# Re-ordered row scaling, third-tile rows and the stores' wait; row c spread by TensorE, last but one block's statistics on ScalarE

## Chip, cores and metric

One Trainium2 chip, eight NeuronCores, one program on all of them, no communication between cores. A core has its own half of one of the four sequences: 4096 tokens, as 32 blocks of 128, and one block ahead of them (the halo for attention and pooling). The metric is the device time of the slowest core in microseconds, the median of the runs.

## What is computed

One decoder layer with adaLN conditioning, on x (4, 8192, 1024) and c (4, 1024), all float32 in HBM:

```
mod = (silu(c) @ w_ada + b_ada)              # 9 rows of 1024: shift, scale, gate for each sub-layer
h = LN(x) * (1 + sc1) + sh1;  x = LN1(alpha*x + 0.5*g1*(silu(h@Wg1) * (h@Wu1)) @ Wd1)
h = LN(x) * (1 + sc2) + sh2;  x = LN2(alpha*x + g2*(concat(window attention(h), pooling(h)) @ w_out))
h = LN(x) * (1 + sc3) + sh3;  x = LN3(alpha*x + 0.5*g3*(silu(h@Wg2) * (h@Wu2)) @ Wd2)
```

Attention has 8 query and 2 key heads of 64, a causal window of 128 with a sink; pooling has four windows (2, 4, 8, 16). The feed-forward width is 2816, 22 chunks of 128.

## The kernel before, in words

A small planner in Python writes each engine's instruction list. `P.op(engine, fn, reads, writes)` appends an instruction to one engine's queue, and works out from the buffers which semaphores it must wait for. Each engine executes its queue in order, so the place at which an operation is appended decides what it stands behind. PSUM banks come from `bk.get` and `bk.free`, 128x1024 float32 row buffers from a ring of five (`xs`), bf16 row buffers from a ring of three (`nr`).

Work that has to run beside the matmuls stands in Python generators in three lanes (`post`, `pre`, `w`). `tick(n)` (line 316) advances each lane by n steps; a step ends at a `yield`. In `ffn` two ticks follow each chunk's gate and up matmuls, and some more stand between the down matmuls.

The order of the work:

- Start (lines 945 to 1010). SyncE issues the load of row c, broadcast to 128 partitions (`crow`, line 948), then four x blocks, then sixteen tiles of w_ada transposed (`adaT`); ScalarE issues three small loads. ScalarE takes Silu of `crow`; VectorE takes the rows' statistics and then the product of each adaT tile with `crow` summed along the row (line 984), which gives a column of shift or scale. ScalarE applies the two to the transposed rows (line 992), and TensorE runs the first two chunks as they come (line 1000). A cast load of a weight page by GpSimd waits for the fourteenth adaT tile.
- `ffn(0, ...)`: nine tiles of tokens, six of four blocks and three of three. Of each tile first 22 chunks: `gateup` (line 651, 16 matmuls), Silu on ScalarE (line 658), product on VectorE (line 659). Then the down matmuls of each block (`down_mm`, line 667), gate (`gated`, line 679), residual (line 683), and a `post_gen` generator in lane `post` that normalizes the block (lines 613 to 641), stores it and its second normalization.
- The rows of the next tile come from `pre_act` (lines 573 to 609) on ScalarE: mean (583, 584), squares (587), the power -1/2 on GpSimd (589, 591), then the row's product (595) and the normalization (597), and a store issued by ScalarE. Between them stand `yield`s. Ahead of a tile's down matmuls a loop (738 to 740) ticks until all rows of the next tile are stored; after the first down half `load_hT` fetches them transposed. The first tile's own output is finished by `first_gate` in lane `w` during the second tile; the adaT products for the rest (`mods`) run in lane `w` from the third tile on.
- Mixer (loop from line 1142 on, one iteration for each of the 32 blocks): statistics of the previous block (`mix_stats`), scores of block n+2 (`scores`, line 853, exponential in line 857), part of the projections of the next tile (`proj`: `k` and `q` by `proj_qk`, line 813, `v` by `proj_v`, line 832, with ScalarE's eviction in line 836), `attend(n + 1, post, mid)`, the rest of the projections, `mix_out`. `attend` calls `post` between ScalarE's Exp (904) and VectorE's last product (907), and `post` is `mix_norm` of the previous block: VectorE's pass (920), ScalarE's row scaling (922), GpSimd's addition (923), the store and the freeing of the buffer. The list `plan` gives iterations i = 2 and 3 of each tile two v projections each, i = 0 the k projection, i = 0 and 1 the q projections.
- `ffn(1, ...)`: eight tiles of four blocks. In the last tile the last block is done by `last_block` (773 to 805): columns in three groups of matmuls (784), each with its gate product (788), residual (790) and statistics (793), then variance, Ln and Exp on ScalarE (797, 798), two passes on VectorE (799, 803), and two stores by SyncE. The block before it goes through `post_gen` as all others: statistics (478), power on GpSimd (483), two passes (620, 623), a store issued by GpSimd (491).
- End: a `nop` on GpSimd (line 1208) waits for all output stores; then the block's end (line 1209) drains each engine and joins them.

## Time and profile before

| | us |
|---|---|
| median of 3 runs | 2271.4 (2270.81 to 2284.31) |
| the profiled execution | 2295.0 |
| its span, first to last instruction, slowest core (7) | 2293.5 |
| spans of the cores 0 to 6 | 2265.0, 2269.3, 2269.0, 2265.6, 2269.1, 2270.0, 2290.2 |

The page of a profile is written for the slowest core. Its rows name an instruction by its line in kernel.py, its engine, and its output and inputs. "Idle before" is how long the engine stood still ahead of an instruction, and the arrow names what ended that. A wait is what a row says; whether it costs time depends on whether the engine is the one that the end waits for. The profile's times are in us from the first instruction of the core that is asked for, so the same instruction stands at different times on different cores.

### The profile page before, as it was taken

The page shows a single profiled execution, that of the slowest core. Times are in us where ns is not written, and L with a number is a line of the kernel's source. Part 1 is how long each engine was busy: PE and PEld are TensorE (multiplying, and loading weights), DVE is VectorE, ACT ScalarE, POOL GpSimd, SP SyncE. Part 2 cuts the span into 40 slices and gives each one's busy share as a digit, 9 for nine tenths or more (in the row PEclk, how much of TensorE's full clock was granted, in tenths as well). Part 3 has the DMA queues.
Part 4 walks back from the last instruction along what each step waited for, and adds up shares of the span by engine and source line. Part 5 has one row for each costly group of instructions (what it writes and reads, how often), then busy time and mean ns, then how long its engine had stood idle before and what let it go on. Part 6 is the DMA issues. An engine that isn't in the chain of part 4 may idle for free.

```text
span 2293.5 us, 31962 instructions; the slowest of 8 cores (2265.0 to 2293.5 us)
## 1 busy us (share of the span) xinstructions
PE 2222.8 (97%) x10954; PEld 1040.7 (45%) x10954; DVE 1192.5 (52%) x1863; ACT 662.6 (29%) x1024; POOL 362.2 (16%) x455
## 2 busy tenths in 40 slices
PE   3999899999999999999999999999999999999996
PEld 1444344444444555554444444444444444444443
DVE  5214763737373743646877764635353535353525
ACT  3111324141413223126667672111111111111110
POOL 3000220201010201102443432001010101010101
PEclk8889999999999999999999999999999999999998
DMA  9972454444443432563796667403030303030300
GB/s 238 189 143 83 147 156 130 139 128 130 137 145 105 142 93 75 139 158 96 188 252 168 161 158 169 125 31 120 28 120 28 120 28 120 29 120 28 111 1 37
DMA packets 165551, 270.31 MB, mean 118 GB/s; under 512 B 102480, under 2 KB 102608, under 8 KB 165264
## 3 DMA queue, kind: packets, MB, share of 16 engines
q1 hardware_dynamic: 130896, 157.03, 24.9%
q0 software_dynamic: 26432, 97.27, 16.8%
q10 hardware_dynamic: 8064, 13.97, 1.6%
q8 instruction: 90, 1.47, 0.3%
q14 instruction: 69, 0.57, 0.1%
HBM read 207.40 MB, written 74.46 MB: 123 GB/s over the span
## 4 chain that ended last, share of the span: by engine, by line
PE 92%; DVE 2%; DMA 2%; issue 2%; SPq 1%; ACT 1%; POOL 0%; DVEq 0%; ACTq 0%; POOLq 0%
PE ps L651 51%; PE ps L667 27%; PE ps L935 5%; PE ps L832 3%; PE ps L813 3%; DMA t_W<-adaT 1%; SPq L351 1%; PE ps L873 1%; PE ps L853 1%; DVE t_stt L478 1%; PE ps L880 1%; DMA t_n<-x_c 0%; POOL t_rs L483 0%; PE ps L890 0%; DMA t_W<-wgu 0%
## 5 line engine op out<-in xcount | busy, mean ns | idle before, releaser
L651 PE MATMUL ps<-t_hT,t_W 128*128 128x512 bf16 (+1 forms) x5952 | 1252.7, 373 | 8.2 <-DVE t_aT L659 5.9
L651 PEld LDWEIGHTS ps<-t_hT,t_W 128*128 128x128 bf16 x5952 | 586.0, 99 | 672.4 <-issue 73.2
L667 PE MATMUL ps<-t_W,t_aT 128*128 128x512 bf16 x2816 | 619.6, 383 | 2.6 <-ACT t_n L583 2.6
L659 DVE TENSOR_TENSOR t_aT<-ps,t_sg 128x512 bf16<-128x512 f32 (+1 forms) x374 | 248.4, 666 | 671.4 <-ACT t_sg L658 668.8
L658 ACT ACTIVATE t_sg<-ps 128x512 bf16<-128x512 f32 (+1 forms) x374 | 215.9, 578 | 1255.2 <-PE ps L651 1121.1
L667 PEld LDWEIGHTS ps<-t_W,t_aT 128*128 128x128 bf16 x2816 | 277.2, 98 | 340.5 <-issue 29.8
L483 POOL TENSOR_TENSOR t_rs<-t_rs,t_mhalf 128x1 f32<-128x1 f32 x169 | 152.9, 905 | 1377.7 <-DVE t_rs L482 1377.6
L478 DVE BATCH_NORM_STATS2 t_stt<-t_xs 128x6 f32<-128x512 f32 x322 | 222.3, 691 | 23.1 <-DVE t_xs L938 0.9
L679 DVE TENSOR_TENSOR ps<-ps,t_gate 128x512 f32<-128x512 f32 x120 | 83.6, 697 | 211.5 <-PE ps L667 211.3
L510 ACT ACTIVATE t_hT<-t_hT,t_msc 128x512 bf16<-128x512 bf16 (+1 forms) x132 | 93.3, 782 | 83.9 <-DMA t_hT<-scr_n 83.9
L935 PE MATMUL ps<-t_W,t_aT 128*128 128x512 bf16 x512 | 115.7, 379 | 0.0
L923 POOL TENSOR_TENSOR t_xs<-t_xs,t_gate 128x1024 f32<-128x1024 f32 x32 | 75.2, 2351 | 118.9 <-ACT t_xs L922 118.9
L620 DVE SCALAR_TENSOR_TENSOR t_xs<-t_xs,t_mv,t_lng 128x1024 f32<-128x1024 f32 x64 | 83.5, 1305 | 7.2 <-DVE t_rs L482 0.8
L623 DVE SCALAR_TENSOR_TENSOR t_xs<-t_xs,t_rs,t_lnb 128x1024 f32<-128x1024 f32 x64 | 83.4, 1303 | 4.3 <-POOL t_rs L483 3.1
L683 DVE TENSOR_TENSOR t_xs<-ps,t_xs 128x1024 f32<-128x1024 f32 x60 | 73.5, 1225 | 10.7 <-DVE ps L679 10.7
L935 PEld LDWEIGHTS ps<-t_W,t_aT 128*128 128x128 bf16 x512 | 49.8, 98 | 56.5
L487 DVE TENSOR_SCALAR t_n<-t_xs,t_mv,t_rs 128x1024 bf16<-128x1024 f32 x61 | 49.9, 819 | 34.7 <-POOL t_rs L483 34.3
L857 ACT ACTIVATE t_aT<-ps 128x1024 bf16<-128x1024 f32 x60 | 58.0, 1019 | 18.0 <-PE ps L853 18.0
L938 DVE TENSOR_TENSOR t_xs<-ps,t_xs 128x1024 f32<-128x1024 f32 x32 | 39.2, 1224 | 38.7 <-PE ps L935 38.5
L385 DVE SCALAR_TENSOR_TENSOR t_xs<-t_xs,t_crow 128x1024 f32<-128x1024 f32 x48 | 58.4, 1216 | 0.3 <-issue 0.3
L491 POOL DMA_DIRECT2D scr_x<-t_xs x65 | 37.9, 584 | 104.1 <-DVE t_xs L623 74.1
L481 DVE BATCH_NORM_AGGREGATE t_mv<-t_stt 128x2 f32<-128x12 f32 x169 | 35.0, 207 | 14.1 <-DVE t_stt L478 0.5
(141 smaller groups left out, 1100.3 us busy)
## 6 DMA issues: line engine op xcount, KB each, us to landing
t_xs<-scr_x SPq DMA_DIRECT2D x92, 512.0 KB, 4.4
scr_x<-t_xs POOLq DMA_DIRECT2D x65, 512.0 KB, 3.5
t_xs<-x_c SPq DMA_DIRECT2D x61, 512.0 KB, 4.7
t_xs<-adaT SPq DMA_DIRECT2D x48, 512.0 KB, 4.4
t_W<-wgu POOLq DMA_DIRECT2D x44, 512.0 KB, 10.1
out_c<-t_xs POOLq DMA_DIRECT2D x31, 512.0 KB, 2.9
scr_n<-t_n ACTq DMA_DIRECT2D x53, 256.0 KB, 2.3
t_W<-wdn POOLq DMA_DIRECT2D x22, 512.0 KB, 45.2
```

Source lines behind the costliest of these rows:

```text
L478: P.op("dve", lambda e, h=h: e.bn_stats(out=stt[:, s, h, :], in_=src[:, h * 512:(h + 1) * 512]), reads=[B_src], writes=[B_st[s]])
L483: P.op("pool", lambda e: e.tensor_tensor(out=rs[:, s, 1:2], in0=rs[:, s, 0:1], in1=mhalf[:], op=ALU.pow), reads=[B_st[s], B_ones], writes= ...
L510: P.op("act", lambda e, v=v, sc=sc, sh=sh: e.activation(out=v, in_=v, func=AF.Identity, scale=sc, bias=sh), reads=rd, writes=[B_H[hb][kc]])
L620: P.op("dve", lambda e: e.scalar_tensor_tensor(out=r[:], in0=r[:], scalar=mv[:, s, 0:1], in1=lg[:], op0=ALU.subtract, op1=ALU.mult), reads ...
L623: P.op("dve", lambda e: e.scalar_tensor_tensor(out=r[:], in0=r[:], scalar=rs[:, s, 1:2], in1=lb[:], op0=ALU.mult, op1=ALU.add), reads=[B, ...
L651: ins = e.matmul(ps[:, b + gu, 0:T], lhsT=W[:, o:o + 128], rhs=hT[:, kc, 0:T], start=(kc == 0), stop=(kc == 7))
L658: P.op("act", lambda e: e.activation(out=sgt[:, i, 0:T], in_=ps[:, b, 0:T], func=AF.Silu), reads=bp(b), writes=[B_sg[i]])
L659: P.op("dve", lambda e: e.tensor_tensor(out=aT[:, fc, 0:T], in0=ps[:, b + 1, 0:T], in1=sgt[:, i, 0:T], op=ALU.mult), reads=bp(b + 1) + [B_ ...
L667: ins = e.matmul(ps[:, bank, :], lhsT=aT[:, fc, b * 128:(b + 1) * 128], rhs=W[:, o:o + 512], start=(fc == 0), stop=(fc == NFC - 1))
L679: P.op("dve", lambda e: e.tensor_tensor(out=ps[:, bank, :], in0=ps[:, bank, :], in1=gate[:, h * 512:(h + 1) * 512], op=ALU.mult), reads=bp ...
L923: P.op("pool", lambda e: e.tensor_tensor(out=r[:], in0=r[:], in1=lb[:], op=ALU.add), reads=[B, Bb], writes=[B])
L935: ins = e.matmul(ps[:, b + h, :], lhsT=l, rhs=wo_v[:, c, h * 512:(h + 1) * 512], start=(c == 0), stop=(c == 7))
```

## The change

Six things are done together.

1. Row c is loaded to one partition (into `lng0`), and TensorE spreads it to 128 partitions by two matmuls with a row of ones; Silu reads the result from PSUM.
2. `pre_act` gets `rest`, further steps between the power and its use; it is 2 for the third tile's rows (made during the second tile). For that tile the loop that ticks until the rows are stored stands behind the first down half instead of before it.
3. In the seventh tile one tick follows each of the first six chunks, not two.
4. `mix_norm` is split. `mix_store` (row scaling, addition, store) stands behind the second part of the projections in iterations i = 2 and 3 of the first seven tiles, else where it was.
5. The last but one block takes its sums on ScalarE (`post_tail`), and its second pass lies between the first gate product and residual of the last block.
6. The output stores of the last four blocks are issued by SyncE with semaphores of their own, and the final `nop` with the waits for all stores is SyncE's.

```diff
-        def pre_act(blks, done):
+        def pre_act(blks, done, rest=0):
...
-                yield
-                yield
+                for _ in range(2 + rest):
+                    yield
...
+        def post_tail(k, blk):
+            r, B = xs_t[k], xs.B[k]
+            lg, Bg, _, lb, Bb, _ = LNP[2]
+            k2 = take(xs)
+            y, By = xs_t[k2], xs.B[k2]
+            P.op("act", lambda e: e.activation(out=small[:, 0:1], in_=small[:, 4:5], func=AF.Exp), reads=[B_const], writes=[B_const])
+            P.op("act", lambda e: e.activation(out=n_t[0], in_=r[:], func=AF.Identity, accum_out=ss[:, 0, 0:1]), reads=[B], writes=[nr.B[0], B_ss[0]])
+            P.op("act", lambda e: e.activation(out=ss[:, 0, 0:1], in_=ss[:, 0, 0:1], func=AF.Copy, scale=-1.0 / D), reads=[B_ss[0]], writes=[B_ss[0]])
+            P.op("dve", lambda e: e.scalar_tensor_tensor(out=y[:], in0=r[:], scalar=ss[:, 0, 0:1], in1=lg[:], op0=ALU.add, op1=ALU.mult),
+                 reads=[B, B_ss[0], Bg], writes=[By])
+            P.op("act", lambda e: e.activation(out=n_t[0], in_=r[:], func=AF.Square, bias=ss[:, 0, 0:1], accum_out=ss[:, 1, 0:1]),
+                 reads=[B, B_ss[0]], writes=[nr.B[0], B_ss[1]])
+            P.op("dve", lambda e: e.tensor_scalar(out=ss[:, 1, 0:1], in0=ss[:, 1, 0:1], scalar1=1.0 / D, scalar2=EPS_POST, op0=ALU.mult, op1=ALU.add),
+                 reads=[B_ss[1]], writes=[B_ss[1]])
+            P.op("act", lambda e: e.activation(out=ss[:, 1, 1:2], in_=ss[:, 1, 0:1], func=AF.Ln), reads=[B_ss[1]], writes=[B_ss[1]])
+            P.op("act", lambda e: e.activation(out=ss[:, 1, 1:2], in_=ss[:, 1, 1:2], func=AF.Exp, scale=-0.5), reads=[B_ss[1]], writes=[B_ss[1]])
+            yield
+            P.op("dve", lambda e: e.scalar_tensor_tensor(out=y[:], in0=y[:], scalar=ss[:, 1, 1:2], in1=lb[:], op0=ALU.mult, op1=ALU.add),
+                 reads=[By, B_ss[1], Bb], writes=[By])
+            outs.append(P.op("sp", lambda e: e.dma_start(out=out_c[blk], in_=y[:]), reads=[By], dma=s_out[blk % 4]))
...
-                store(out_c[blk], B_none, xs, k)
-                outs.append((xs.st[k], P.dcnt[xs.st[k]]))
+                if blk >= NOWN - 4:
+                    outs.append(P.op("sp", lambda e: e.dma_start(out=out_c[blk], in_=r[:]), reads=[B], dma=s_out[blk % 4]))
+                else:
+                    store(out_c[blk], B_none, xs, k)
+                    outs.append((xs.st[k], P.dcnt[xs.st[k]]))
...
-            lanes["post"].append(post_gen(f, k, blk))
+            if f == 0 or blk != NOWN - 2:
+                lanes["post"].append(post_gen(f, k, blk))
...
-                            lanes["pre"].append(pre_act(tiles[t + 1], ready))
+                            lanes["pre"].append(pre_act(tiles[t + 1], ready, 2 if t == 1 else 0))
...
-                    tick(2)
+                    tick(1 if f == 0 and t == 6 and fc < 6 else 2)
...
-                if not last:
-                    while len(ready) < len(tiles[t + 1]):
-                        tick()
+                while not (last or f == 0 and t == 1) and len(ready) < len(tiles[t + 1]):
+                    tick()
...
                     if b == 0 and not last:
+                        while len(ready) < len(tiles[t + 1]):
+                            tick()
                         load_hT(2 * f, tiles[t + 1], 0)
...
-                    last_block(xk[nb], nb, blks[nb])
+                    last_block(xk[nb], nb, blks[nb], post_tail(xk[nb - 1], blks[nb - 1]))
...
+        def last_block(k, b, blk, tail):
             finish_lane("post")
+            next(tail)
...
+                for _ in tail:
+                    pass
...
-            P.op("act", lambda e: e.activation(out=small[:, 0:1], in_=small[:, 4:5], func=AF.Exp), reads=[B_const], writes=[B_const])
...
-        def mix_norm(k, s, n):
+        def mix_norm(k, s):
...
+        def mix_store(k, s, n):
+            r, B = xs_t[k], xs.B[k]
+            lb, Bb = LNP[1][3], LNP[1][4]
...
-        load(crow[:], c_row.partition_broadcast(128), B_crow, s_crow)
+        load(lng0[0:1, :], c_row, B_lng, s_lng)
...
-        P.op("act", lambda e: e.activation(out=crow[:], in_=crow[:], func=AF.Silu), reads=[B_crow], writes=[B_crow])
+        P.op("dve", lambda e: e.memset(lnb0[0:1, 0:128], 1.0), writes=[B_lnb])
...
+        cb = bk.get(2)
+
+        def spread(e):
+            for h in range(2):
+                ins = e.matmul(ps[:, cb + h, :], lhsT=lnb0[0:1, 0:128], rhs=lng0[0:1, h * 512:(h + 1) * 512], start=True, stop=True)
+            return ins
+        P.op("pe", spread, reads=[B_lng, B_lnb], writes=bp(cb, 2))
+        P.op("act", lambda e: e.activation(out=crow[:], in_=pair(cb), func=AF.Silu), reads=bp(cb, 2), writes=[B_crow])
+        bk.free(cb, 2)
...
+            behind = i >= 2 and t < 7
...
+                def post(p=prev, s=s, behind=behind):
+                    mix_norm(p[0], s)
+                    if not behind:
+                        mix_store(p[0], s, p[1])
...
             proj(hb, nb, pb)
+            if behind:
+                mix_store(prev[0], s, prev[1])
...
-        P.op("pool", lambda e: e.nop(), waits=outs)
+        P.op("sp", lambda e: e.nop(), waits=outs)
```

## Rows read from the trace of the kernel before

**Rows 1.** The page, part 1: busy us (share of the span), instructions

```profile
PE 2222.8 (97%) x10954; PEld 1040.7 (45%) x10954; DVE 1192.5 (52%) x1863; ACT 662.6 (29%) x1024; POOL 362.2 (16%) x455
```

**Rows 2.** All cores: us from first to last instruction, granted TensorE clock

```profile
core 2: 2269.0 us, clock 0.993
...
core 5: 2270.0 us, clock 0.991
...
core 7: 2293.5 us, clock 0.980
```

**Rows 3.** Core 5, waits of TensorE: us in total, times, longest

```profile
PE ps L568 <- ACT t_aT L972: 23.9, 1, 23.9
...
PE ps L651 <- DVE t_aT L659: 5.9, 5, 1.7
PE ps L813 <- ACT t_W L836: 4.6, 6, 0.8
PE ps L651 <- DVE t_mv L481: 2.6, 3, 1.6
...
PE ps L667 <- ACT t_n L583: 2.6, 1, 2.6
...
PE ps L832 <- ACT t_W L836: 0.9, 2, 0.4
```

**Rows 4.** Core 5, DMA, 40 slices of 0 to 20 us; us to landing

```profile
GB/s 0 0 0 0 106 189 165 256 174 82 200 291 347 329 395 260 319 351 327 373 324 346 320 320 352 410 303 369 303 328 393 377 369 385 320 238 287 352 287 270
...
t_crow<-c_row SPq DMA_DIRECT2D x1, 512.0 KB, 6.0
```

**Rows 5.** Core 5, timeline: start us, us, instruction [idle before <-releaser]

```profile
43.73 1.23 DVE L984 SCALAR_TENSOR_TENSOR t_W<-t_W,t_crow 128x1024 f32<-128x1024 f32 x1 [0.59 <-DMA t_W<-adaT]
```

**Rows 6.** Core 5, timeline, ScalarE in the second tile

```profile
242.65 0.29 ACT L595 ACTIVATE t_ss<-t_ss 128x1 f32<-128x1 f32 x1 [5.26 <-POOL t_ss L591]
...
244.86 0.60 ACT L658 ACTIVATE t_sg<-ps 128x512 bf16<-128x512 f32 x1 [0.58 <-ACT t_n L597]
```

**Rows 7.** Cores 2, 5, windows: busy PE, PEld, DVE, ACT, POOL, clock, DMA

```profile
240.00:250.00 10.00, 7.40 (x36) 3.17 (x34) 4.10 (x9) 5.52 (x10) 2.68 (x6) 1.00 0.48 164
...
240.00:250.00 10.00, 7.40 (x28) 2.85 (x26) 3.83 (x8) 5.83 (x12) 3.06 (x6) 0.83 0.48 148
```

**Rows 8.** Core 5, timeline, TensorE in the seventh tile

```profile
762.03 2.76 PE L651 MATMUL ps<-t_hT,t_W 128*128 128x384 bf16 x16 [1.73 <-DVE t_aT L659]
```

**Rows 9.** Core 5, timeline, the mixer at block 23

```profile
1277.34 1.15 ACT L922 ACTIVATE t_xs<-t_xs,t_rs 128x1024 f32<-128x1024 f32 x1 [0.22 <-DVE t_xs L920]
...
1277.70 0.76 PE L853 MATMUL ps<-t_W 64*128 64x512 bf16 x4
...
1278.39 0.68 ACT L836 ACTIVATE t_W<-ps 128x640 bf16<-128x640 f32 x1
```

**Rows 10.** Core 5, timeline, the last blocks

```profile
2236.99 1.59 POOL L483 TENSOR_TENSOR t_rs<-t_rs,t_mhalf 128x1 f32<-128x1 f32 x1 [5.33 <-DVE t_rs L482]
...
2241.74 11.70 PE L784 MATMUL ps<-t_W,t_aT 128*128 128x512 bf16 x66
...
2244.21 1.49 DVE L478 BATCH_NORM_STATS2 t_stt<-t_xs 128x6 f32<-128x512 f32 x2
...
2249.39 0.69 DVE L788 TENSOR_TENSOR ps<-ps,t_gate 128x512 f32<-128x512 f32 x1
```

**Rows 11.** Core 5, groups by line of ScalarE: xcount, busy us, mean ns

```profile
L587 ACT ACTIVATE t_n<-t_xs,t_ss 128x1024 bf16<-128x1024 f32 x25 | 28.6, 1143 | 0.7
...
L794 ACT ACT_TABLE_LOAD x1 | 1.3, 1283 | 0.0
```

**Rows 12.** Core 5, line 1209: duration ns min/median/max, first and last start

```profile
L1209 POOLq DRAIN  x1: 8799/8799/8799, 2260.9 to 2260.9; - x1
```

**Rows 13.** Cores 7, 5, windows, columns as rows 7

```profile
54.00:198.00 144.00, 144.00 (x571) 60.79 (x570) 31.00 (x53) 20.12 (x30) 8.90 (x17) 0.81 0.76 142
...
250.00:2240.00 1990.00, 1979.82 (x9929) 934.80 (x9927) 1063.24 (x1634) 602.18 (x926) 320.55 (x385) 1.00 0.42 112
```

More of the change, by code:

```diff
@@ L609, in pre_act @@
                 yield from norm()
+        def post_tail(k, blk):
[18 more added lines that the diff above has]
+            outs.append(P.op("sp", lambda e: e.dma_start(out=out_c[blk], in_=y[:]), reads=[By], dma=s_out[blk % 4]))
         outs = []
+        s_out = [P.sem(f"d_out{i}") for i in range(4)]
         def post_gen(f, k, blk):
@@ L770, in ffn @@
                 if f == 1 and last:
-                    last_block(xk[nb], nb, blks[nb])
-        def last_block(k, b, blk):
+                    last_block(xk[nb], nb, blks[nb], post_tail(xk[nb - 1], blks[nb - 1]))
+        def last_block(k, b, blk, tail):
             finish_lane("post")
+            next(tail)
             b0, b1 = bk.get(2), bk.get(2)
@@ L915, in mix_stats @@
             return s
-        def mix_norm(k, s, n):
+        def mix_norm(k, s):
             r, B = xs_t[k], xs.B[k]
-            lg, Bg, _, lb, Bb, _ = LNP[1]
+            lg, Bg = LNP[1][:2]
             P.op("dve", lambda e: e.scalar_tensor_tensor(out=r[:], in0=r[:], scalar=mv[:, s, 0:1], in1=lg[:], op0=ALU.subtract, op1=ALU.mult),
                  reads=[B, B_st[s], Bg], writes=[B])
+        def mix_store(k, s, n):
+            r, B = xs_t[k], xs.B[k]
+            lb, Bb = LNP[1][3], LNP[1][4]
             P.op("act", lambda e: e.activation(out=r[:], in_=r[:], func=AF.Copy, scale=rs[:, s, 1:2]), reads=[B, B_rs[s]], writes=[B])
@@ L1158, in build_program @@
                 more_g()
-            post = (lambda p=prev, s=s: mix_norm(p[0], s, p[1])) if prev is not None else None
+            behind = i >= 2 and t < 7
+            post = None
+            if prev is not None:
+                def post(p=prev, s=s, behind=behind):
+                    mix_norm(p[0], s)
+                    if not behind:
+                        mix_store(p[0], s, p[1])
             if n + 1 < NOWN:
@@ L1202, in build_program @@
         s = mix_stats(prev[0])
-        mix_norm(prev[0], s, prev[1])
+        mix_norm(prev[0], s)
+        mix_store(prev[0], s, prev[1])
         load_gate(2, gate[:], B_gate, s_gate)
```

## The prediction

> **What bounds the kernel now.** I read the page's busy shares first: TensorE is busy for 97% of the span [rows 1], so nothing can be won that isn't a wait of TensorE, the start, or the end. Second, the cores: the profiled execution took 2295.0 us because cores 6 and 7 ran their first 198 us at a granted clock of 0.81; the slowest core that did not is core 5 with 2270.0 us [rows 2, 13]. Its span plus the 1.5 us that lie around the profiled span (2295.0 less 2293.5) is 2271.5 us, and the median of the runs is 2271.4, so I sum on core 5 and take that as the time of an ordinary execution. Third, TensorE's waits on core 5 [rows 3]: apart from the start they are few and small, about 17 us in all. Fourth, the end: the instructions of the block's last line, where GpSimd holds a DRAIN of 8.80 us after everything else has stopped [rows 12].
>
> **Row c by TensorE.** Removed: a 512 KB broadcast transfer, first in SyncE's queue. Added: a 4 KB one, a small memset, two fp32 matmuls, and a Silu that reads PSUM. The transfer stood ahead of the four x tiles and sixteen adaT tiles; the DMA engines then run at some 320 to 370 GB/s [rows 4], so 0.524 MB less is 0.524/0.35 = 1.5 us. Bounds: crow needed 6.0 us from issue to landing in the slow first microseconds (100 to 250 GB/s), so up to 2.7 us; and below, 0.8 us, as a part may go into TensorE's half clock just after it. The chain that starts TensorE is fed by adaT: VectorE's product with adaT still waits for a landing at 43.73 us, and all that follows it up to the first full gate matmuls is its chain [rows 5]. I take 1.5 us, the steady rate, to which most of the landings belong. The matmuls have no row: between one 128x512 bf16 matmul's 0.4 us and some 2 us each; they lie in the 23.9 us in which TensorE waits anyway [rows 3] and cost nothing; without that cover, 1 to 4 us. Silu is ready before VectorE has finished its row statistics, as now.
>
> In the DMA: Bandwidth & Descriptors page of the Trainium skill, section Bandwidth, the ceiling is 436 GB/s; by that the transfer is worth 1.2 us and the sum 0.3 us less. The trace's slices lie below it.
>
> **Third tile's rows.** These rows are made while the second tile runs. On core 5 TensorE waits 2.6 us before the first down matmul of that second tile [rows 3]. Read upwards: ACT's small row product waited 5.26 us for GpSimd's power, which stood behind other GpSimd work, and only at 244.86 came the Silu (20th of 22) that the matmul needs [rows 6]. With two more steps between the power and its use, and every row's power, scale and step counted through the lane, the second row block's scale comes after the Silu of the 21st chunk, not before the 20th. That Silu can then run once VectorE frees its buffer, near 240, and VectorE's product ends near 243.4, before TensorE's last gate matmul (243.9). So the whole 2.6 us goes. Late next is the 22nd Silu, now behind that scale: it ends near 247.5, and its chunk is wanted at 243.9 + 20 x 0.216 = 248.2, so it fits by some tenths. The tick loop that moves behind the first down matmuls gives ACT's remaining rows no earlier or later place against the last Silu; its stores and the transpose loads have 30 us of cover. Bounds: 1.0 (the 22nd Silu slips) to 2.8. The VectorE waits of this tile (some 5 of the 8.5 us on L659 and L481) [rows 3] stay: VectorE has the same work. A clock dip goes with this gap on some cores: core 5 was at 0.83 in 240 to 250 us, core 2, with the same gap, at 1.00 [rows 7]: 1.7 us that only some cores had. Core 2 ended at 2269.0, so for the slowest core this is worth at most 1.0; I leave it out of the sum.
>
> **Seventh tile's ticks.** One tick in place of two in its first six chunks removes no work. The tile of 384 columns needs a bank each 2.6 us, while VectorE finishes two row blocks; TensorE waits 1.73 us [rows 8] and, in the next chunk, 0.5. Three ticks fewer stand ahead of the product that frees the bank, some 1.3 us each, so it is 4 us earlier; the rest is done in chunks 6 to 9, where VectorE lags by about 0.6 us a chunk with banks to spare. 2.1 of 2.2 us go; bounds 0.5 and 2.2. The adaT products lose six ticks, and had ended with 140 us in hand.
>
> **Mixer: scaling behind the v projection.** Six times TensorE waits 0.77 us before the k projection for ACT's eviction L836, and twice 0.45 us before a v projection: 4.6 + 0.9 [rows 3]. L922 (1.15 us) runs just before L836, whose matmuls are long done [rows 9]. Swapped, L836 starts 1.05 us sooner (1278.39 less 1277.34), ends near 1278.0, and the bank is free before TensorE is (the scores L853 end at 1278.46). L922 ends where L836 ended, so the exponentials behind both start as before; the GpSimd addition and the store run 0.7 us later, and SyncE's next x1 load into that buffer has an iteration of 10 us as cover. Gain 5.5; bounds 2 (the exponentials, now first on ACT's queue, hold the next bank) and 5.5.
>
> **Tail.** The last block but one loses its two statistics (1.49), aggregate, GpSimd power and the wait for it [rows 10], and gets two ACT passes (L587: 1.14) [rows 11]. On core 5: residual ends 2244.1, ACT's mean 2245.8, VectorE's first pass 2247.1, squares and variance 2247.5, gate product of the last block 2248.3, second pass (waits for Exp, 2248.1) 2249.6, so the residual of the last block starts near 2249.6, now 2250.25: 0.7 us. Bounds: -1.9, if Square costs two table loads of 1.28 [rows 11], and 0.8. On core 5 that run's last matmuls ended only at 2253.44 (66 in 11.70 us, a lower clock), which would hide it [rows 10]; on the cores at full clock it does not.
>
> Of the table: the ScalarE: Activation LUTs page of the Trainium skill, Table sets, has the cheap functions in every set as filler. Here Square and Identity run between Silus with no load, so the trace agrees for Silu's set; none shows it for Ln and Exp. A switch costs 2.66 us by that page, two of them would make the tail 4.6 us longer than in my sum.
>
> **Stores' wait.** The waits for all output stores move from GpSimd to SyncE, the last four blocks' stores with them. Now GpSimd waits for the last landing, then DRAINs for 8.80 us, and only then the other engines are released [rows 12]. After the change GpSimd's last instruction is the power of the block before the last but one, ended at 2238.6 [rows 10], so its DRAIN ends by 2248, twelve before the last landing. From the last landing to the end remain SyncE's nop, its DRAIN and the release: 0.5 in place of 9.2. Gain 8.7; bounds 0 and 8.8. Three stores more on SyncE: their waits stand ahead of no load that is wanted within microseconds, apart from the last block's, which has 10.
>
> **Sum.** 1.5 + 2.6 + 2.1 + 5.5 + 0.7 + 8.7 = 21.1. 2271.4 - 21.1 = 2250.3 us.
>
> **Rivals.**
> A: more comes than I count. The slow first transfers give 2.7 instead of 1.5, the clock dip goes (1.0), and the shorter start or VectorE's looser tile give 1 to 2: 2250.3 - 3.7 = about 2246.6. For: crow's own landing was slow, and the dip follows the gap. Against: core 2 had no dip. 0.25.
> B: the mixer's wait is replaced by another (ACT has the same work), and the third tile gives half: 2250.3 + 3.5 + 1.3 = 2255.1. Against: ACT idles several us in each iteration. 0.17.
> C: the DRAIN doesn't move: if it takes what it takes because the core ends and not because GpSimd does, the change doesn't do what it says: 2250.3 + 8.7 = 2259.0. For: its length is 8.80 with nothing running [rows 12]. Against: other engines' DRAINs come as each ends. 0.07.
> D, slower: the clock. Cores 6 and 7 got 0.81 for 144 us [rows 13] and ended 20 to 23.5 us after core 5 [rows 2]. If matmuls at 5 us and a denser TensorE make this the common state of the slowest core, the time is 2250.3 + 23.5 = 2273.8, slower than before. It decides once a stretch of over 130 us at 0.81 is in every execution. Against: one run of three was above 2272. 0.04.
>
> The page TensorE: Matmul & The Clock Gate of the Trainium skill (Seeing it yourself) has all of a die at 13/16 once three of its cores are dense. Here core 5 held 1.00 from 250 to 2240 us [rows 13], with all eight dense: the trace differs, and D is a matter of one early stretch.
>
> **Chances.** Forecast 0.47, A 0.25, B 0.17, C 0.07, D 0.04. A measurement tells about 1% (22.7 us) from no change, so faster by over 1% is below 2248.7: A nearly whole, and a quarter of the forecast's own spread of 2 us: 0.34. Slower by over 1% (above 2294.1) needs D and more: 0.02. Range 2245.0 to 2257.5, which leaves out C, D and the ends.
>
> **What would show it.** Right: GpSimd's DRAIN near 2240 to 2250 and under 1 us from the last landing to the end; no wait of the k projection for L836's successor; none of 2.6 before the second tile's down matmuls; the adaT landings 1.5 us earlier; TensorE not waiting in the seventh tile; no table load between the tail's Square and Ln. Wrong: the DRAIN starting last, a new wait of TensorE on ACT's exponentials or on VectorE in the mixer, or an early stretch at 0.81 on all cores.

## The result, and the profile after

The changed kernel takes 0.9954 of the time of the kernel before (95% interval 0.9935 to 0.9972), some 10.5 us less than its 2271.4. The forecast was 2250.3, which is 21.1 less; half of it came, and the time lies above the forecast's range. Of both kernels some executions ran several per cent longer, with the cores of one die at a lower clock, and the ratios of this document leave them out. The profiled execution took 2261.8 us. Its cores, which answer to [rows 2]:

```profile
core 0: 2245.5 us, clock 0.996
core 1: 2254.1 us, clock 0.994
...
core 3: 2253.0 us, clock 0.993
core 4: 2260.0 us, clock 0.993
core 5: 2244.5 us, clock 0.995
...
core 7: 2250.7 us, clock 0.996
```

Cores 0 and 5 are where the forecast wanted the slowest one (2250.3 less 1.5 is 2248.8), and better. The other six are 5 to 16 us behind them, and the time of a run is that of its slowest core. So the question is what the six do that the two don't. A table of stages answers it: from TensorE's rows of each core, the first matmul of a stage to the first of the next, the median over the eight cores (lowest and highest where they differ by over 1 us; the last matmul by its start):

```
stage, us                               before               changed            forecast of the difference
start to first full gate matmul         51.6 (50.4-52.6)     49.3 (48.3-50.3)   -1.5
second tile, gate and up                83.8 (80.6-86.1)     80.4 (78.1-81.6)   -2.6
second tile, down                       39.4 (38.0-39.7)     38.0               (clock, left out)
third to sixth tile                     455.8                455.8              0
seventh tile, gate and up               59.7                 57.2               -2.1
ninth tile, gate and up                 64.1                 70.6 (65.8-75.6)   0
its down matmuls, and the mixer         339.1                335.7              -5.5
FFN2                                    932.1                932.1              0
last matmul to the end                  18.6                 8.7                -9.4
```

Every part of the change did what it was forecast to do or more, except the mixer, and one stage that the prediction doesn't name at all lost 1.7 to 11.5 us: the ninth tile, which is FFN1's last. TensorE's waits on core 4, the slowest, show where (in total, times, longest):

```profile
PE ps L462 <- DMA t_xs<-w_out: 9.8, 1, 9.8
...
PE ps L882 <- DVE t_aT L936: 2.3, 2, 1.2
...
PE ps L842 <- DVE t_aT L936: 0.9, 1, 0.9
PE ps L692 <- ACT t_ss L595: 0.9, 1, 0.9
```

The waits of 4.6, 0.9 and 2.6 us of [rows 3] are gone, or nearly. New is the first row: L462 is a small fp32 product of wmixT with w_out, made by the generator `fold_out` in the ninth tile. The gate matmuls stand behind it in TensorE's queue and wait too, and VectorE and ScalarE run dry. The windows of core 4 (columns as [rows 7]) have the price:

```profile
928.00:942.00 14.00, 11.29 (x70) 6.57 (x68) 4.77 (x11) 2.95 (x6) 1.13 (x2) 0.99 1.02 206
942.00:952.00 10.00, 2.96 (x4) 1.32 (x5) 0.00 (x0) 0.00 (x0) 0.00 (x0) 0.50 0.92 199
```

No engine but TensorE computes anything in 942 to 952, and the granted clock is 0.50, half speed. Who is late? The timeline of core 4 in the tile (it begins at 907.9) answers; here are GpSimd's and SyncE's DMA issues (start, us, instruction):

```profile
918.25 0.58 POOL L491 DMA_DIRECT2D scr_n<-t_n  x1 [1.55 <-DVE t_n L487]
...
920.91 6.17 SPq L498 DMA_TRANSPOSE t_n<-scr_n  x2
...
927.28 0.50 SPq L351 DMA_DIRECT2D t_xs<-scr_g  x1
...
927.93 0.33 SPq L351 DMA_DIRECT2D t_xs<-wmixT  x1
...
928.36 1.62 SPq L351 DMA_DIRECT2D t_xs<-w_out  x3
...
928.82 0.55 POOL L1107 DMA_DIRECT2D t_W<-w_in  x1 [0.23 <-issue]
```

And the same of the kernel before, core 5 (the tile begins at 915.9):

```profile
915.83 5.34 SPq L498 DMA_TRANSPOSE t_n<-scr_n  x2
921.38 0.40 SPq L351 DMA_DIRECT2D t_xs<-scr_g  x1
921.93 0.33 SPq L351 DMA_DIRECT2D t_xs<-wmixT  x1
...
922.36 13.73 SPq L351 DMA_DIRECT2D t_xs<-w_out  x3
...
926.18 0.58 POOL L491 DMA_DIRECT2D scr_n<-t_n  x1 [1.55 <-DVE t_n L487]
...
937.01 0.55 POOL L1065 DMA_DIRECT2D t_W<-w_in  x1 [0.24 <-PE ps L651]
```

Before, SyncE issued its transposed load with the tile's start, and the first load of w_out 6.5 us behind it. Now the transposed load is issued 13.0 us behind the start, 2.7 us after GpSimd's store of block 28's normalized rows (the first row), and the first w_out load 20.4 (18.0 to 19.5 on the other cores). GpSimd's cast of w_in (2.5 MB) keeps its place, 20.9 (21.1 before). Issue and landing of each load, put together from the trace's DMA issues and the counts of their semaphores (us behind the tile's start; the last three columns are when TensorE begins the L462 products of the first three loads):

```
                            1st w_out      2nd            3rd            w_in cast      L462 begins
before, core 5              6.5 -> 14.8    14.7 -> 18.5   19.9 -> 25.0   21.2 -> 43.2   31.2  35.5  42.4
changed, core 5             18.0 -> 25.1   18.6 -> 30.0   19.6 -> 44.3   20.9 -> 44.1   31.2  35.5  44.7
changed, core 1             18.0 -> 26.9   18.6 -> 32.6   19.8 -> 47.0   20.9 -> 45.9   31.2  35.5  47.3
changed, core 4             20.4 -> 40.8   20.9 -> 45.1   21.4 -> 46.3   20.9 -> 44.2   41.1  47.0  53.9
```

On four of the cores the third load is the one to look at. It is issued at the same 19.7 us or so in both kernels, a microsecond before the cast. Before, the two ahead of it had landed, and it took 5.1 us. Now scr_g, wmixT and three loads of w_out (2.3 MB) are issued within 3 us; the third is still behind the others when the cast begins, and lands when the cast is done, 23 to 28 us after its issue. TensorE wants it at 42.4 and starts 0.3 to 0.4 us after the landing, on cores where the waits name VectorE's L507 too. On cores 3, 6 and 7 the second load is late already: wanted at 35.5, it lands at 39.5 to 42.3. On core 4 SyncE was 2.4 us later still, and its three loads landed between 3.4 us before and 2.1 us behind the cast's end.

Why does the transposed load wait for block 28? In `g_hook0` that load takes one row buffer by name, n[2], where the normalized rows take the buffer that has been free longest. With the third-tile part the buffers are handed out in another order from block 3 on; the rows of the third tile hold theirs two steps longer, which I take for the reason (that part's two edits were not tried apart). The semaphores of the stores show the order:

```
normalized rows of block   3   4   5   6   7  ...  27  28  29
buffer, before             2   0   1   2   0        2   0   1
buffer, changed            0   2   1   0   2        0   2   1
```

0 and 2 have changed places, and nothing puts them back. Block 28 now sits in n[2] when the load wants it. The theory, then: a label, a hold on SyncE, the w_out loads in a bunch on top of the cast, TensorE's wait, the clock. Rivals: a denser TensorE is slowed by the chip there whatever the buffer (rival D of the prediction, in another place); or the ticks taken from the seventh tile push work into the ninth.

### The profile page after: what moved, and what is told of

Its sections match the earlier page's. It is cut to its first block, busy times and chain, and to the rows that moved or that the text cites. A ratio compares the mean times of both kernels' runs of the same rounds, so it can differ in the third digit from the quotient of the medians.

```text
span 2260.0 us, 31981 instructions; the slowest of 8 cores (2244.5 to 2260.0 us)
## 1 busy us (share of the span) xinstructions
PE 2202.9 (97%) x10958; PEld 1036.6 (46%) x10958; DVE 1193.4 (53%) x1861; ACT 663.5 (29%) x1031; POOL 359.9 (16%) x451
## 4 chain that ended last, share of the span: by engine, by line
PE 90%; DVE 3%; DMA 3%; issue 2%; SPq 1%; ACT 1%; POOL 0%; DVEq 0%; ACTq 0%; POOLq 0%
PE ps L676 51%; PE ps L692 27%; PE ps L968 4%; PE ps L842 3%; PE ps L861 3%; DMA t_W<-adaT 1%; DMA t_xs<-w_out 1%; SPq L351 1%; DVE t_stt L478 1%; PE ps L902 1%; PE ps L882 1%; PE ps L909 0%; PE ps L462 0%; PE ps L919 0%; DMA t_W<-wgu 0%
## 5 line engine op out<-in xcount | busy, mean ns | idle before, releaser
L676 PE MATMUL ps<-t_hT,t_W 128*128 128x512 bf16 (+1 forms) x5952 | 1235.8, 370 | 5.7 <-DVE t_aT L684 4.2
L692 PE MATMUL ps<-t_W,t_aT 128*128 128x512 bf16 x2816 | 611.4, 379 | 0.9 <-ACT t_ss L595 0.9
L968 PE MATMUL ps<-t_W,t_aT 128*128 128x512 bf16 x512 | 115.7, 379 | 0.0
```

Source lines behind the costliest of these rows:

```text
L676: ins = e.matmul(ps[:, b + gu, 0:T], lhsT=W[:, o:o + 128], rhs=hT[:, kc, 0:T], start=(kc == 0), stop=(kc == 7))
L692: ins = e.matmul(ps[:, bank, :], lhsT=aT[:, fc, b * 128:(b + 1) * 128], rhs=W[:, o:o + 512], start=(fc == 0), stop=(fc == NFC - 1))
L968: ins = e.matmul(ps[:, b + h, :], lhsT=l, rhs=wo_v[:, c, h * 512:(h + 1) * 512], start=(c == 0), stop=(c == 7))
```

## Experiments on the lost half

**The changed kernel, label put right.** No instruction added or moved, only the buffer:

```diff
                 if fc == 0:
                     finish_lane("w")
                     load_ln(1, (0,))
+                    nr.free.remove(2)
+                    nr.free.append(2)
```

> The changed kernel with one thing else: at the start of the ninth tile of FFN1 the row buffer n[2] goes to the end of the free list, so the normalized rows of block 28 go to n[1] and not to n[2]. No instruction is added, removed or moved; only the buffer differs. Theory (the label of the buffer): SyncE's first transposed load of the ninth tile no longer waits for block 28's store out of the same buffer, so the loads of w_out behind it are issued some 12 us earlier, before the w_in cast and not with it. The ninth tile's gate and up part goes from 65.8 to 75.6 us (by core) back to 64.1 us on every core, TensorE waits nowhere before the fold's matmuls (L462 of the changed kernel), the clock holds 1.00 there, and the slowest core ends 6 to 10 us sooner: ratio to the kernel before 0.989 to 0.992, against 0.9954 of the changed kernel. Rival 1 (the clock: a denser TensorE is what the chip slows there): the stage stays at 66 to 76 us with its dips, ratio 0.995. Rival 2 (the ticks taken from the seventh tile shift the work of the later tiles): the same, ratio 0.995.

Measured: ratio 0.9891 (0.9867 to 0.9915), median 2250.1 us. The stage takes 64.1 to 64.3 us on all cores, no wait at L462, no clock below 1.00 there, cores from 2244.4 to 2248.4. Core 4's first w_out load is issued before the tile begins, and the median to landing is 5.0:

```profile
900.81 22.88 SPq L351 DMA_DIRECT2D t_xs<-w_out  x3
```

```profile
t_xs<-w_out SPq DMA_DIRECT2D x8, 512.0 KB, 5.0
```

Both rivals fall: TensorE does the same work here in less time than in the changed kernel, and the seventh tile's ticks are as in the changed one. It is also the version that beats both kernels.

**The kernel before, label put wrong.** The mirror image: `nr.free.appendleft(2)` in place of `append(2)`. Every engine's queue is the kernel before's, instruction by instruction.

> The kernel before, with one thing else: at the start of the ninth tile n[2] goes to the head of the free list, so block 28's rows go to n[2]. The order of instructions on every engine is that of the kernel before, to the last one. Theory (label): the transposed load on SyncE waits for block 28's store, the w_out loads are issued some 10 us later, and the ninth tile's gate and up part goes from 64.1 us to between 66 and 76 us by core: slower than the kernel before by 5 to 10 us, ratio 1.002 to 1.0045. Rivals 1 and 2: nothing changes, ratio 1.000 within 0.001, and the stage stays at 64.1 us.

Measured: 1.0045 (1.0026 to 1.0064), at the expectation's upper end. The stage takes 64.4 to 81.8 us, median 70.3, a wider spread than the 66 to 76 expected. The worst is core 2, whose first three w_out loads took 25.0 us (median) to land:

```profile
PE ps L462 <- DMA t_xs<-w_out: 14.8, 1, 14.8
```

A label alone, with no other edit, costs 10 us (6 to 15 by the interval). A larger dose, n[2] for block 29, whose rows are stored some 10 us later, was not measured.

**The third-tile part alone on the kernel before.**

```diff
-        def pre_act(blks, done):
+        def pre_act(blks, done, rest=0):
...
-                yield
-                yield
+                for _ in range(2 + rest):
+                    yield
...
-                            lanes["pre"].append(pre_act(tiles[t + 1], ready))
+                            lanes["pre"].append(pre_act(tiles[t + 1], ready, 2 if t == 1 else 0))
...
-                if not last:
-                    while len(ready) < len(tiles[t + 1]):
-                        tick()
+                while not (last or f == 0 and t == 1) and len(ready) < len(tiles[t + 1]):
+                    tick()
...
                     if b == 0 and not last:
+                        while len(ready) < len(tiles[t + 1]):
+                            tick()
```

> The kernel before with the change's third-tile part alone (two more steps between GpSimd's power and ACT's use of it in the second tile, and the loop that waits for the rows moved behind the first down matmuls). Theory: this part alone hands the buffers out in the other order from block 3 on, and so brings both its gain (2.6 us of TensorE's wait before the second tile's down matmuls, and the clock dip after it) and the loss in the ninth tile (2 to 11 us by core): slowest core slower by 3 to 8 us than before, ratio 1.001 to 1.0035. Rival 1 (clock from a denser TensorE overall): TensorE is hardly denser here, so no loss, ratio 0.9985. Rival 2 (the seventh tile's ticks): they are as before, so no loss, ratio 0.9985.

Measured: 1.0027 (1.0009 to 1.0045): slower than before. Second tile 80.2 and 38.0 us in place of 83.8 and 39.4, so the gain is there; ninth tile 70.4 (64.3 to 73.4), so the loss is too. Block 3's rows go to n[0]. The cause sits in this part alone; the ticks of the seventh tile are untouched here.

**The cast later in the program.** In the changed kernel `if fc == 6:` became `if fc == 12:` for the w_in cast.

> The changed kernel with GpSimd's w_in cast (2.5 MB) issued at chunk 12 of the ninth tile in place of chunk 6, some 17 us later; the buffer stays n[2], so SyncE's loads are as late as in the changed kernel. If the collision of the w_out loads with the cast makes the loss: the w_out loads land in 6 to 8 us in place of up to 20, TensorE waits at most 2 us before the fold, and the stage is 64 to 66 us on all cores, ratio 0.990 to 0.992. If lateness alone makes it (the loads stand 12 us later than they should, cast or no cast): half or more of the loss stays, ratio 0.993 to 0.996. If the cast then lands too late for the block behind it, a new wait stands near the first projections.

Measured: 0.9929 (0.9896 to 0.9962), stage 66.5 to 75.9 us. But the edit did nothing: on all eight cores the cast was issued 20.9 us behind the tile's start, as in the changed kernel. No GpSimd instruction stands between chunks 6 and 12, so its queue is the same. The run tells nothing of the cast; it is a second sample of the changed kernel, and its interval takes that one in.

**Four kernels on plain loads.** The 48 transposed loads became plain ones of as many bytes, same queue and waits; the transposition of the rows is left out. This also tells whether the transposed load itself is at fault.

```diff
-                P.op("sp", lambda e, q=q: e.dma_start_transpose(out=H[hb][:, 4 * q:4 * q + 4, 0:nb * 128], in_=src[:, q * 512:(q + 1) * 512]),
+                P.op("sp", lambda e, q=q: e.dma_start(out=H[hb][:, 4 * q:4 * q + 4, 0:nb * 128], in_=part(q)),
```

(`part(q)` is the same columns of the same blocks, untransposed; for tiles of three blocks, the first block's 384 columns four times.)

> The kernel before with each of its 48 transposed loads of the normalized rows replaced by a plain load of as many bytes into the same tile, on the same queue, with the same waits; the transposition of the rows is left out, so later matmuls work on rows that are not transposed. It is the base for the three kernels beside it. Expected: the same stages as before where the loads have cover (tiles 3 to 9), the ninth tile's gate and up part 64.1 us, ratio 0.998 to 1.002. If a plain load is much slower or faster from issue to landing, the first projections of the mixer show it.

> The changed kernel with the same plain loads (the transposition of the rows left out). Theory: a plain load waits for block 28's store out of n[2] just as the transposed one did, so the ninth tile's gate and up part again takes 65 to 76 us, and the kernel stands 0.994 to 0.997 to the plain kernel before. Rival (it is the transposed load itself that hinders the transfers beside it): the stage is back at 64.1 us and the ratio is 0.989 to 0.991.

Measured: the kernel before with plain loads 0.9999 (0.9981 to 1.0017), ninth tile 64.1; the changed one 0.9941 (0.9923 to 0.9960), ninth tile 69.9 (65.9 to 71.7). Both behave as with transposed loads in the ninth tile, and the rival falls. (The ratios of all plain kernels are to the kernel before itself.)

On that base, the held load behind the first three of w_out on SyncE's queue (the block `if fc == 4:` of `g_hook0`, which takes n[2] and calls `load_hT`, at `if fc == 11:`; block 28 stays in n[2]):

> As the changed kernel with plain loads (transposition left out), block 28 still in n[2], but the load of those rows moved on SyncE's queue from chunk 4 to chunk 11 of the ninth tile, behind the loads of scr_g and wmixT and the first three of w_out. Theory (what costs is that the w_out loads stand behind the held load): the first w_out load is issued 1 to 7 us behind the tile's start, the stage takes 64.1 us on all cores, 0.988 to 0.991 to the kernel before. Rival (the buffer or the rows made from it come late): a wait at the modulation of chunk 14 or in the projections, 0.993 or more.

Measured: 0.9904 (0.9883 to 0.9925), ninth tile 64.1 to 64.3 on all cores; the first w_out load of core 2 is issued 2.9 us before the tile begins. What counts is not the buffer but what stands behind its load. And the cast held back, this time by a wait:

```diff
-                if fc == 6:
+                if fc == 12:
+                    P.op("pool", lambda e: e.nop(), reads=[B_aT[12]])
                     P.op("pool", lambda e: e.dma_start(out=W[:, 0:5 * PG], in_=w_in_d), writes=B_page[0:5], dma=s_page[0])
```

> As the changed kernel with plain loads (transposition left out), with a wait on GpSimd's queue ahead of the w_in cast for VectorE's product of chunk 12 of the ninth tile: the cast is issued 36 to 38 us behind the tile's start in place of 20.9. (To move it in the program alone had left it at 20.9, since nothing stood between on GpSimd's queue.) SyncE's loads are as late as in the changed kernel. If lateness alone makes the loss, the wait before the fold is 1 to 5 us on each core and the stage takes 66 to 71 us. If the collision of w_out with the cast makes most of it, the stage takes 64 to 66 us on every core and the w_out loads land in 6 to 8 us. A cast that lands too late would show as a wait of TensorE for w_in behind the ninth tile.

Measured: 0.9909 (0.9889 to 0.9928), ninth tile 64.1 to 66.5, median 64.4. SyncE's loads are as late and as bunched as in the changed kernel, yet no core waits at L462. Core 2 of the changed kernel with plain loads first, and then of this one:

```profile
926.45 19.33 SPq L351 DMA_DIRECT2D t_xs<-w_out  x5
...
928.84 0.54 POOL L1115 DMA_DIRECT2D t_W<-w_in  x1 [0.23 <-issue]
...
955.25 3.75 PE L462 MATMUL ps<-t_xs 128*128 128x512 f32 x4 [4.69 <-DVE t_n L515]
```

```profile
928.06 19.21 SPq L351 DMA_DIRECT2D t_xs<-w_out  x5
...
940.66 1.88 PE L462 MATMUL ps<-t_xs 128*128 128x512 f32 x4
...
947.51 0.54 POOL L1116 DMA_DIRECT2D t_W<-w_in  x1 [17.41 <-PE ps L462]
```

Landings on these cores, worked out as above: the third load 20.1 -> 46.9 with the cast at 20.9 -> 46.7, and 19.8 -> 30.2 with the cast at 38.0 -> 61.3. So neither cause is enough alone: bunched loads without the cast land 12 us before they are wanted, the cast with loads spread out costs nothing (the kernel before), and both together cost 1.7 to 11.5 us. The 2.3 us that core 2 still loses are the same collision one step on. The sixth w_out load is issued at 44.4, lands at 64.2, 2.9 us behind the held cast, and VectorE waits for it with the products of the last chunks behind it in its queue; TensorE's first down matmul waits for these:

```profile
973.83 1.23 DVE L455 TENSOR_TENSOR t_W<-t_xs 128x1024 bf16<-128x1024 f32 x1 [6.58 <-DMA t_xs<-w_out]
...
976.00 4.26 PE L700 MATMUL ps<-t_W,t_aT 128*128 128x512 bf16 x19 [2.31 <-DVE t_aT L692]
```

## Experiments on the sizes of the terms

All four are the kernel before with plain loads (transposition of the rows left out) and one part of the change; the edits are those of the diff above. The stages are set against those of the plain kernel before. The ratios are to the kernel before itself and come out larger than the stages (for the mixer 5 to 11 us against 3.8). Of the runs that the ratios use, that kernel has one core over 8 us behind the median of its cores in 10 of 47; the plain kernels without the loss in the ninth tile have none in 34. So the sizes below are those of the stages.

> The plain-load kernel before (transposition of the rows left out) with the stores' wait alone: it stands on SyncE in place of GpSimd, and the last four blocks' stores are issued by SyncE. Forecast's term: GpSimd's DRAIN starts near 2240 us and is over before the last landing, so TensorE's last matmul to the end takes 18.6 less 8.7 = 9.9 us, ratio to the kernel before 0.996. If the tail's statistics are worth nothing or cost, the stretch falls to the changed kernel's 8.7 or below. Rival C (the DRAIN doesn't move): the stretch stays at 18.6 us, ratio 1.000.

Measured: last matmul to end 9.8 us in place of 18.8 in the profiled execution (the timed runs gave no ratio): 9.0 for a forecast of 8.7, or 8.8 against the 18.6 of the kernel before. Rival C falls. Core 5's DRAINs (duration in ns, start) of the whole changed kernel show it, to be read beside [rows 12]:

```profile
L1260 POOLq DRAIN  x1: 10194/10194/10194, 2221.9 to 2221.9; - x1
...
L1260 SPq DRAIN  x1: 7/7/7, 2244.2 to 2244.2; - x1
```

GpSimd's DRAIN is over at 2232.1, twelve us before the end.

> As the one before (plain loads, transposition left out, stores' wait on SyncE), with the change's tail as well: the last block but one's statistics on ScalarE. Forecast's term: 0.7 us less than the stores alone (bounds: 1.9 more to 0.8 less), so 8.7 to 9.2 us from TensorE's last matmul to the end. The changed kernel has 8.7. If ScalarE's Square between Silu and Ln costs two table loads, the stretch is over 11 us.

Measured: 8.7 us, so the tail's statistics are worth 1.1 for a forecast of 0.7; ratio 0.9943 (0.9920 to 0.9966). The changed kernel's core 5, ScalarE and VectorE at the end:

```profile
2228.81 1.06 ACT L617 ACTIVATE t_n<-t_xs 128x1024 bf16<-128x1024 f32 x1 [28.52 <-DVE t_xs L708]
...
2230.34 1.15 ACT L621 ACTIVATE t_n<-t_xs,t_ss 128x1024 bf16<-128x1024 f32 x1
...
2231.94 0.20 ACT L625 ACTIVATE t_ss<-t_ss 128x1 f32<-128x1 f32 x1 [0.35 <-DVE t_ss L623]
2232.23 0.20 ACT L626 ACTIVATE t_ss<-t_ss 128x1 f32<-128x1 f32 x1
```

Identity, Square, Ln and Exp stand 0.1 to 0.4 us apart, with no table load between them: the 1.28 us load [rows 11] is now ahead of them. The bound of -1.9 us wasn't met. The Trainium skill (ScalarE: Activation LUTs, Table sets) has the cheap functions, of which it names identity, in every set. The trace agrees for the set of Ln and Exp too; Square, which the page doesn't name there, ran without a load as well.

> The plain-load kernel before (transposition left out) with the mixer part alone: ScalarE's scaling of the finished row block behind the v projection in the third and fourth block of each tile. Forecast's term: the stretch from the ninth tile's down matmuls to FFN2's first gate matmul goes from 339.1 to 333.6 us. The changed kernel has 335.7, with two new waits of 1.1 and 1.2 us for VectorE's attention product before the scores; if these come from the mixer part itself, 335.7 here too, ratio 0.9985. If they come from another part (the work left over from FFN1), 333.6, ratio 0.9976.

Measured: 339.1 to 335.3 us, 3.8 in place of 5.5; ratio 0.9964 (0.9950 to 0.9978). Core 5's waits of TensorE have none for the eviction, and this in its place:

```profile
PE ps L861 <- DVE t_aT L915: 2.0, 2, 1.1
```

So the new waits come from the part itself. They stand in the iterations of the blocks at 1064.8 and 1106.4 us (core 5 of the kernel with the label put right). There TensorE no longer waits 0.77 us before the k projection, but 1.1 and 1.2 us between the first two and the last two matmuls of the scores ahead of it, for the bank that VectorE's attention product frees. In the kernel before, that product ended 0.1 us before the last two matmuls of the scores began (1072.32 and 0.69 against 1073.15), so it was nearly due. Two things made it late. TensorE comes 0.5 us sooner, since its wait of 0.45 us before a v projection one iteration earlier is gone. And VectorE comes 0.6 us later: one of its products takes 2.27 us in place of 1.69, as it ends with GpSimd's addition beside it, and the change runs that addition later. Core 5 of the kernel before, then of the one with the label put right:

```profile
1062.73 2.35 POOL L923 TENSOR_TENSOR t_xs<-t_xs,t_gate 128x1024 f32<-128x1024 f32 x1 [3.41 <-ACT t_xs L922]
1063.54 1.69 DVE L507 TENSOR_SCALAR t_hT<-t_hT,t_msc 128x512 bf16<-128x512 bf16 x1
```

```profile
1054.34 2.36 POOL L956 TENSOR_TENSOR t_xs<-t_xs,t_gate 128x1024 f32<-128x1024 f32 x1 [4.00 <-ACT t_xs L955]
1054.58 2.27 DVE L507 TENSOR_SCALAR t_hT<-t_hT,t_msc 128x512 bf16<-128x512 bf16 x1
...
1064.76 0.39 PE L882 MATMUL ps<-t_n,t_W 64*128 64x512 bf16 x2 [1.09 <-DVE t_aT L936]
```

No run takes these two apart.

> The plain-load kernel before (transposition left out) with row c alone: a 4 KB transfer, two matmuls on TensorE that spread it, and the Silu from PSUM, in place of the 512 KB broadcast. Forecast's term: the first full gate matmul starts 1.5 us sooner (bounds 0.8 to 2.7). The changed kernel has it 2.1 us sooner (median over the cores), and no other part of the change stands ahead of it, so 2.1 here, ratio 0.999. If the saving is noise of the start, 0 to 1.

Measured: the first full gate matmul 49.9 us behind the start in place of 52.9 (medians; each spreads over 2.1 to 2.6 us), ratio 0.9978 (0.9965 to 0.9991). 3.0 alone, and 2.0 to 2.3 in the kernels with transposed loads: more than the 1.5 forecast, around its upper bound of 2.7.

## Why the prediction was wrong

By its own steps:

- **Row c**: right in kind, mis-sized: 1.5 forecast, 2.0 to 3.0 measured. The 512 KB were costed at the steady rate of 350 GB/s. They stood first in the queue, where core 5's slices of [rows 4] have 100 to 250. The adaT landings show that the saving is made there: the first tile lands at 14.0 us in place of 16.3, the sixteenth at 44.0 in place of 46.2 (medians over the cores, changed against before).
- **Third tile's rows, the local part**: right. The 2.6 us went (0.2 to 1.2 are left before the down matmuls, within the bound), and the dip of the clock behind it is gone on all cores: 38.0 in place of 39.4 us, which I had left out.
- **Third tile's rows, what hangs on it**: this is the step that failed. The prediction says of the moved loop that "its stores and the transpose loads have 30 us of cover", and costs the edit inside the second tile. It also changes which buffer each later block gets, and 650 us later one load is tied to n[2] by name. I followed times through the lanes and took the free list to be neutral. In its place the runs show a loss of 1.7 to 11.5 us by core in the ninth tile; the slowest of eight cores sets the time, so a run pays near the upper end: 0.9954 less 0.9891 is 0.0063, or 14 us, some 7 more or less by the two intervals.
- **Seventh tile's ticks**: right; 2.5 for 2.1, just over the bound of 2.2.
- **Mixer**: rival B's first half came true. 3.4 to 3.8 for 5.5, within the bounds of 2 to 5.5, but the new wait is on VectorE's product and not on the exponentials. The step that was put at nothing is the GpSimd addition that runs later; one of VectorE's products ends 0.6 us later with it.
- **Tail, and the stores' wait**: right; 1.1 for 0.7 (bound 0.8) and 8.8 to 9.0 for 8.7.
- **Sum**: with the label put right the kernel takes 2250.1 us, the forecast was 2250.3. That is partly luck: the mixer's 1.7 to 2.1 too little is made up by the start, the clock in the second tile and the tail.
- **The rivals**: D held that the clock could eat the gain, from an early stretch at 0.81. The half clock in the ninth tile is a consequence of TensorE's wait, and it went with it. Rival A's sources (a larger start, no clock dip) were real, and hidden under the loss. None of the four was the one that happened, and the range had no room for it: it was made from the terms that I had listed.

## What to carry to other kernels

An edit that changes how long a buffer is held changes the owner of every buffer after it; where one step takes a buffer by its name, print the order of owners before and after, and look at what is queued behind that step. Before a new loss is put down to contention or to the clock, look at issue times against the stage's start: 20.4 in place of 6.5 us led to the cause. An instruction moved in a program moves nothing if its engine's queue has nothing in between. And a wait removed in a loop is worth its length less the next wait on the same path; that one may not be in the trace yet, so look at how far ahead of its use each other input comes.

## What the runs showed of the hardware that I had not expected

- Once a DMA's wait holds SyncE, everything behind it waits, though the transfers are independent: some 12 to 14 us here for the first w_out load. The Trainium skill (DMA: Bandwidth & Descriptors, Anatomy of one DMA — SWDGE (gpsimd) path) says that the semaphore wait is made by the issuing sequencer before dispatch and never by a DMA engine; the trace agrees, for SyncE's queue too.
- A 512 KB load issued 1 us before a 2.5 MB cast took 5.1 us to land where the loads ahead of it had landed, and 23 to 28 us with two others still under way. The cast itself took 22.0 and 23.2 us on core 5, 20.9 and 25.0 on core 1, so the load gave way far more than the cast.
- VectorE's bf16 product L507 takes 0.40 us by itself; begun beside GpSimd's fp32 addition, it took 1.69 to 2.41 us in the mixer iterations above, and in the two pairs shown it ended 0.15 us behind the addition.
- Not every wait of TensorE brings the half clock. In the changed kernel's ninth tile core 5's wait of 2.1 us cost 2.3 us of the stage with the clock at 1.00, core 1's of 4.8 cost 6.6 with 3.4 us at 0.5 behind it: the clock then adds about a third.
- GpSimd's DRAIN took 8.80 us when it came last and 10.19 to 10.20 when it ran beside the other engines' work. I had taken its length as fixed; off the path it held nothing up.
- The two fp32 matmuls that spread row c show as four of 1.06 to 1.19 us each, as the prediction's upper bound of some 2 us for one had it. They lie under the wait at the start.

```profile
L992 PE MATMUL ps<-t_lng,t_lnb x4: 1056/1056/1188, 3.0 to 5.7; 1*128 1x512 f32 x4
```

- Left open: on one core each of two profiled executions (the kernel before with the label put wrong, and the one with the cast later in the program) TensorE stood another 11.0 to 13.2 us in the mixer near 1100 us, and the clock was at half for 13.7 us in and behind that wait. VectorE waited there for SyncE's load of a block of x1 (with the cast later: issued at 1088.9, wanted from 1099.4, landed at 1111.5). On both cores the second of the two transposed loads ahead of it took 25.0 and 28.8 us to land, where the first took 8.6 and 8.8, and all that was issued behind it landed with it or later. Why it took so long isn't shown, nor whether this is what makes a core of the kernel before late in 10 of 47 runs; that the 34 runs of plain kernels have no such core points that way.
